# Modulation slabs between product groups, gates and branches weights-stationary, first norm by tile, and a scatter added from PSUM, in the first block of a two-block model

**Trace summary.** The page is one execution under the profiler, slowest core; times in us unless marked ns, Lnnn a source line. Parts: engine busy times, 40 slices in busy tenths (PEclk is TensorE's granted clock), DMA queues, the critical chain, the costliest instruction groups (busy, mean ns, idle before and its releaser), DMA issues.

```text
span 2475.5 us, 30968 instructions
## 1 busy us (share of the span) xinstructions
PE 2039.6 (82%) x13426; PEld 1068.5 (43%) x13426; DVE 664.7 (27%) x1539; ACT 412.0 (17%) x967; POOL 21.9 (1%) x42
## 2 busy tenths in 40 slices
PE   6998899898888888877989865667766599889987
PEld 4444554445433333333544431233332266556655
DVE  1030550045112222223342220221001325322532
ACT  2010620002111111001151110100000122222222
POOL 2000000000000000000000000000000000000000
PEclk8999999998999999998999977789898899999999
DMA  9127114721799999994312459999999922132220
GB/s 336 68 73 283 54 35 170 275 99 69 296 409 409 409 408 406 406 407 159 119 52 102 155 215 409 409 406 403 403 403 404 353 102 102 68 136 102 102 77 18
DMA packets 191206, 576.30 MB, mean 233 GB/s; under 512 B 7424, under 2 KB 16080, under 8 KB 191072
## 3 DMA queue, kind: packets, MB, share of 16 engines
q1 hardware_dynamic: 188096, 567.31, 59.6%
q0 software_dynamic: 2512, 6.84, 0.9%
q10 hardware_dynamic: 464, 0.16, 0.0%
HBM read 573.24 MB, written 1.05 MB: 232 GB/s over the span
## 4 chain that ended last, share of the span: by engine, by line
PE 40%; DMA 24%; issue 13%; PEld 10%; DVE 6%; PEldq 3%; ACT 3%; SPq 1%; DVEq 0%
DMA ring<-w_up_e 15%; PE ps L1038 6%; PE ps L667 6%; PEld ps L667 4%; DMA ring<-w_down_e 4%; PE ps L800 3%; PEldq L677 3%; PE ps L956 3%; PEld ps L987 3%; PE ps L757 2%; PE ps L1179 2%; DMA ring<-w_xkv 2%; PE ps L1046 2%; DMA ring<-w_in 1%; PE ps L450 1%
## 5 line engine op out<-in xcount | busy, mean ns | idle before, releaser
L956 PE MATMUL ps<-ring,reg_bc 128*32 128x512 f32 x3072 | 404.3, 664 | 161.6 <-DMA ring<-w_up_e 152.0
L667 PE MATMUL ps<-ring,reg_a 128*128 128x512 f32 (+1 forms) x928 | 393.8, 585 | 12.9 <-DMA ring<-w_in 8.1
L956 PEld LDWEIGHTS ps<-ring,reg_bc 128*32 128x32 f32 x3072 | 94.7, 116 | 446.5 <-DMA ring<-w_up_e 246.4
L667 PEld LDWEIGHTS ps<-ring,reg_a 128*128 128x128 f32 x928 | 176.6, 192 | 227.1 <-issue 215.0
L1975 DVE TENSOR_TENSOR reg_e<-ps,reg_e 128x512 f32<-128x512 f32 x48 | 33.0, 687 | 454.1 <-PE ps L928 454.1
L1038 PE MATMUL ps<-ring,reg_a 128*128 128x512 f32 (+2 forms) x448 | 145.9, 484 | 8.3 <-issue 5.4
L987 PE MATMUL ps<-ring,reg_bc 128*32 128x256 f32 x2048 | 117.1, 380 | 27.4 <-issue 23.2
L2019 DVE COPY reg_a<-ps 32x256 f32<-32x256 f32 x192 | 80.7, 420 | 193.8 <-PE ps L987 191.4
L1442 ACT ACTIVATE reg_bc<-ps 128x512 f32<-128x512 f32 x48 | 28.7, 597 | 609.7 <-PE ps L956 609.7
L1038 PEld LDWEIGHTS ps<-ring,reg_a 128*128 128x128 f32 x448 | 76.1, 194 | 74.2 <-issue 71.0
L987 PEld LDWEIGHTS ps<-ring,reg_bc 128*32 128x32 f32 x2048 | 70.0, 110 | 66.3 <-issue 29.1
(11 more groups left out here) (333 smaller groups left out, 2071.5 us busy)
## 6 DMA issues: line engine op xcount, KB each, us to landing
ring<-w_gate_e SPq DMA_DIRECT2D x128, 1024.0 KB, 12.4
ring<-w_up_e SPq DMA_DIRECT2D x128, 1024.0 KB, 15.2
ring<-w_down_e SPq DMA_DIRECT2D x64, 2048.0 KB, 16.1
ring<-w_in SPq DMA_DIRECT2D x34, 2048.0 KB, 9.2
ring<-w_ada SPq DMA_DIRECT2D x24, 2048.0 KB, 15.4
ring<-w_out SPq DMA_DIRECT2D x8, 2048.0 KB, 9.0
ring<-w_xkv SPq DMA_DIRECT2D x8, 1024.0 KB, 15.8
ring<-w_br_global SPq DMA_DIRECT2D x4, 1024.0 KB, 8.1
```

The source lines that it names most:

```text
L667: mm = pe.matmul(ps[b][:, c0:c1], lhs(t, k), w[:, k, c0:c1], start=(q == 0), stop=(q == len(chunks) - 1))
L956: mm = pe.matmul(ps[s][32 * j:32 * j + 32, :], XGT[:, s, 2 * q + k, e * CAP:(e + 1) * CAP], w[:, j // 2, k, (j % 2) * COL:(j % 2 + 1) * CO ...
```

**Starting point.**

| what | before |
|---|---|
| median of 3 runs | 2480.64 us (2479.21 to 2481.49) |
| profiled execution, its own time | 2477.32 us, span 2475.5 us |
| TensorE (PE) busy, granted clock | 2039.6 us (82%), 0.943 of full speed |
| VectorE (DVE), ScalarE (ACT) busy | 664.7 us (27%), 412.0 us (17%) |
| layer 0: start to experts, experts | 0 to 623 us, 623 to 1121 us |
| layer 1: start to experts, experts | 1121 to 1450 us, 1450 to 1970 us |
| turning M in layer 0, PE, line 767 | 4.0 us busy, 1.6 us idle before |
| one addition to `X` of the last scatter, DVE, line 1978 | 0.69 us |

**Task.**

```python
def gated_merge(gate_cols, f_mix, o_g, o_w, w_br_fourier, w_br_global, w_br_window, w_out):
    g = jax.nn.sigmoid(gate_cols).reshape(gate_cols.shape[:-1] + (N_BRANCH, D_MODEL))
    m = (g[..., 0, :] * (f_mix @ w_br_fourier)
         + g[..., 1, :] * (o_g @ w_br_global)
         + g[..., 2, :] * (o_w @ w_br_window))
    return m @ w_out
...
def first_block(x, c, ctx, c_ctx, w_ada, b_ada, norm1_g, w_in, ...):
...
    for l in range(DEPTH):                       # DEPTH = 2
        need_ctx = l < DEPTH - 1
        mod = silu_c @ w_ada[l] + b_ada[l]
        mod_c = silu_cc @ w_ada[l] + b_ada[l]
        sh1, sc1, g1, sh2, sc2, g2 = jnp.split(mod, 6, axis=-1)
        csh1, csc1, cg1, csh2, csc2, cg2 = jnp.split(mod_c, 6, axis=-1)
        h = modulate(rms_norm(x, norm1_g[l]), sh1, sc1)
        hc = modulate(rms_norm(xc, norm1_g[l]), csh1, csc1)
        y, yc = mixer_sublayer(h, hc, cos, sin, w_in[l], q_norm_g[l], k_norm_g[l], sink[l],
                               w_br_fourier[l], w_br_global[l], w_br_window[l], w_out[l], need_ctx)
        x = x + g1[:, None, :] * y
        h = modulate(rms_norm(x, norm2_g[l]), sh2, sc2)
        x = x + g2[:, None, :] * expert_choice_ffn(h, w_router[l], w_gate_e[l], w_up_e[l], w_down_e[l])
        if need_ctx:                             # the context takes the same two steps, in layer 0 alone
...
    return rms_norm(x, final_g)
```

**Patch.** The 20 modulation slabs are placed two between each two neighbouring slabs of the mixer, in layer 0; a product of one comes after an even product group, its turn after the next group. ScalarE does their copies and biases in place of VectorE. The Fourier steps go between the product groups of the second and third slab (`qkv`), the head turns between the gate groups of the second and third gate slab (layer 1: the third alone). Gates and branches take the weights as the stationary operand and 512 tokens (layer 1: 256) as the moving one, so M comes out turned (`MT`) and its turning is dropped. The first norm goes tile by tile; in layer 1 it starts between the last scatter pieces. The gate `GB` is multiplied in where the experts' rows leave PSUM, so that a scatter piece is one addition from PSUM. The order of the slabs, the products on TensorE and their callers:

```diff
-            if l == 0 and s:
-                plan += [("ada", 0, ada) for ada in range(*ADA_LATER[s - 1])]
-        plan += [("branch", l, 0)]
-        for s in range(3):
-            plan.append(("gate", l, 3 + s))
-            if l == 0:
-                plan += [("ada", 1, ada) for ada in range(4 * s, 4 * s + 4)]
-        plan += [("branch", l, 1)]
+        mixer = [("qkv", s) for s in range(3)] + [("gate", s) for s in range(3)] + [("branch", 0)]
+        mixer += [("gate", 3 + s) for s in range(3)] + [("branch", 1)]
+        for n, (kind, s) in enumerate(mixer):
+            if l == 0 and n:
+                plan += [("ada",) + divmod(ada, 12) for ada in (2 + 2 * n, 3 + 2 * n)]
+            plan.append((kind, l, s))
         plan += [("out", l, s) for s in range(2)]
         for e in range(E):
             plan += [("expert", l, 6 * e + s) for s in range(4)]
@@ -78,17 +72,32 @@
 
 
 
+OUT_BANK = [{(0, 2): 4, (0, 3): 5, (1, 2): 2, (1, 3): 3, (0, 0): 0, (0, 1): 1, (1, 0): 0, (1, 1): 1},
+            {(0, 0): 4, (0, 1): 5, (1, 0): 0, (1, 1): 1}]
...
+        def ada_product(n):
+
+            l, s = divmod(n, 12)
+            i = where[("ada", l, s)]
+            w = slab_view(i)
+            slab_wait(pe, i)
+            pe.wait_ge(*(at(f"ada_row@{l}", s) if s else at("ada_row@0", 12)))
             for k in range(KC):
...
+                for j in range(4):
+                    mm = pe.matmul(ps[6][32 * j:32 * j + 32, 0:P], CT[:, k, :],
+                                   w[:, k, j * P:j * P + P], start=(k == 0), stop=(k == KC - 1))
+            mm.then_inc(sem(f"ada_mm@{l}"), 1)
+            last_release(pe)
+
+        def ada_turn(n):
+
+            l, s = divmod(n, 12)
+            pe.wait_ge(*at(f"ada_row@{l}", s + 1))
+            pe.wait_ge(*(at(f"ada_done@{l}", s) if s else at("ada_done@0", 12)))
+            pe.transpose(ps[7][:, 0:P], diag[:, (n % 2) * P:(n % 2 + 1) * P], ident[:, :]
+                         ).then_inc(sem(f"ada_turned@{l}"), 1)
 
...
+        def gate_group(l, b, j, n):
+
+            i = where[("gate", l, b)]
+            w = slab_view(i)
+            slab_wait(pe, i)
+            bank_free(j)
+            for k in range(KC):
+                mm = pe.matmul(ps[j][:, 0:n], w[:, k, j * P:(j + 1) * P], HT[:, k, 0:n],
+                               start=(k == 0), stop=(k == KC - 1))
+            group_done(mm, f"gate@{l}", j)
+
+        def branch_groups(l, half, j, tokens):
+
+            i = where[("branch", l, half)]
+            w = slab_view(i)
+            slab_wait(pe, i)
+            for b, (k0, k1) in enumerate(((0, 2), (2, 6), (6, 8))):
+                n = (half * 4 + j) * 3 + b
+                if half and j * 3 + b < 4:
+                    pe.wait_ge(*at(f"gate@{l}_read{n % 4}", 6))
+                elif n >= 4:
+                    pe.wait_ge(*at(f"merge@{l}", n - 3))
+                for k in range(k0, k1):
+                    mm = pe.matmul(ps[n % 4][:, 0:tokens], w[:, k, j * P:(j + 1) * P], OT[:, k, 0:tokens],
+                                   start=(k == k0), stop=(k == k1 - 1))
+                mm.then_inc(sem(f"br@{l}"), 1)
+
...
+        def turn_heads(l, m):
+
+            c = (m + 6) % 8
+            if m == 0:
+                pe.wait_ge(*at(f"four@{l}_out", 4 if l == 0 else 2))
+                pe.wait_ge(*at(f"rope@{l}", 4))
+            if m >= 2:
+                pe.wait_ge(*at(f"qkt@{l}", m - 1))
+            for t in range(4 if l == 0 or c >= 6 else 2):
+                src0 = (256, 384, 512, 640, 1024, 1152, 768, 1280)[c]
+                mm = pe.transpose(ps[4 + m % 2][:, t * P:t * P + P], PROJ[:, t, src0:src0 + P], ident[:, :])
+            mm.then_inc(sem(f"qk_turned@{l}"), 1)
...
+                qkv_group(l, 0, 2)
+                qkv_group(l, 0, 3)
+            last_release(pe)
+            for s in (1, 2):
+                for t in range(4):
+                    qkv_group(l, s, t)
+                    if l == 0:
+                        ada = 2 + 2 * s + t // 2
+                        step = 2 * (s - 1) + t // 2
+                        if t % 2 == 0:
+                            ada_product(ada)
+                            fourier_tokens(0, step)
+                        else:
+                            ada_turn(ada)
+                            fourier_channels(0, step)
+                    elif s == 1 and t % 2 == 0:
+                        fourier_tokens(1, t // 2)
+                    elif s == 1:
+                        fourier_channels(1, t // 2)
+                last_release(pe)
+            for b in range(3):
+                for j in range(4):
+                    gate_group(l, b, j, tokens)
+                    if l == 0:
+                        ada = 8 + 2 * b + j // 2
+                        if j % 2 == 0:
+                            ada_product(ada)
+                        else:
+                            ada_turn(ada)
+                        if b:
+                            turn_heads(0, 4 * (b - 1) + j)
+                    elif b == 2:
+                        turn_heads(1, 2 * j)
+                        turn_heads(1, 2 * j + 1)
+                last_release(pe)
             pe.wait_ge(*at(f"qkt@{l}", 8))
-            for t in tiles:
-                pe.wait_ge(*at(f"gate@{l}_read{t}", 3))
...
             pe.wait_ge(*at(f"at@{l}_o_read", len(pairs)))
+            for j in range(4):
+                branch_groups(l, 0, j, tokens)
+                if l == 0 and j % 2 == 0:
+                    ada_product(14 + j // 2)
+                elif l == 0:
+                    ada_turn(14 + j // 2)
+            last_release(pe)
+            for b in range(3):
+                for j in range(4):
+                    if b == 0:
+                        pe.wait_ge(*at(f"merge@{l}", 9 + j))
+                    gate_group(l, 3 + b, j, tokens)
+                    if l == 0 and j % 2 == 0:
+                        ada_product(16 + 2 * b + j // 2)
+                    elif l == 0:
+                        ada_turn(16 + 2 * b + j // 2)
+                last_release(pe)
+            for j in range(4):
+                branch_groups(l, 1, j, tokens)
+                if l == 0 and j % 2 == 0:
+                    ada_product(22 + j // 2)
+                elif l == 0:
+                    ada_turn(22 + j // 2)
+            last_release(pe)
...
```

ScalarE and VectorE take these parts (`add_rows`, and the copy of the experts' rows):

```diff
...
+        def ada_row(n):
+            l, s = divmod(n, 12)
+            act.wait_ge(*at(f"ada_mm@{l}", s + 1))
+            act.wait_ge(*(at(f"ada_turned@{l}", s - 1) if s >= 2 else at("ada_turned@0", 11 + s)))
+            act.activation(diag[:, (n % 2) * P:(n % 2 + 1) * P], ps[6][:, 0:P], ACT.Copy).then_inc(sem(f"ada_row@{l}"), 1)
+
+        def ada_column(n):
+            l, s = divmod(n, 12)
+            act.wait_ge(*at(f"ada_turned@{l}", s + 1))
+            for j in range(4):
+                c = 4 * s + j
+                ins = act.activation(MODT[:, l, c, :], ps[7][:, 32 * j:32 * j + 2], ACT.Identity,
+                                     bias=vec0t[:, 64 * l + c:64 * l + c + 1])
+            ins.then_inc(sem(f"ada_done@{l}"), 1)
+
...
+        def heads_in(l, m):
+            c = (m + 6) % 8
+            act.wait_ge(*at(f"qk_turned@{l}", m + 1))
+            if c < 6:
+                n = 4 * P if l == 0 else 2 * P
+                ins = act.activation(QKT[:, c, 0:n], ps[4 + m % 2][:, 0:n], ACT.Copy, scale=0.125)
+            else:
+                for g in range(2):
+                    for half in range(2):
+                        ins = act.activation(QKT[64 * half:64 * half + 64, 6 + 2 * (c - 6) + g, :],
+                                             ps[4 + m % 2][64 * g:64 * g + 64, :], ACT.Copy)
+            ins.then_inc(sem(f"qkt@{l}"), 1)
 
...
-                    dve.tensor_tensor(YT[:, n % 2, :], ps[6 + n % 2][:, :], GB[:, s, cols], ALU.mult
+                    dve.tensor_tensor(X[:, 2 * s + t, cols], X[:, 2 * s + t, cols], ps[6 + n % 2][:, :], ALU.add
                                       ).then_inc(sem(f"y_read@{l}"), 1)
-                    dve.wait_ge(*at(f"y_read@{l}", m + 1))
-                    dve.tensor_tensor(X[:, 2 * s + t, cols], X[:, 2 * s + t, cols], YT[:, n % 2, :], ALU.add
-                                      ).then_inc(sem(f"x_add@{l}"), 1)
 
             def memory_gained():
...
-                        ins = dve.tensor_copy(OE[l][r:r + CAP, e // 4 % 2, s, j * SEQ:(j + 1) * SEQ],
-                                              ps[4 + s][CAP * j:CAP * (j + 1), 0:SEQ])
+                        ins = dve.tensor_tensor(OE[l][r:r + CAP, e // 4 % 2, s, j * SEQ:(j + 1) * SEQ],
+                                                ps[4 + s][CAP * j:CAP * (j + 1), 0:SEQ],
+                                                GB[CAP * j:CAP * (j + 1), s, j * SEQ:(j + 1) * SEQ], ALU.mult)
                     ins.then_inc(sem(f"oe@{l}"), 1)
...
+            if l == 0:
+                add_rows(E // 4 - 1, range(4))
+                n1_normed(1, 0)
```

(198 more changed lines are left out.)

298 lines of the change are left out of this document (120 added, 178 removed).

**Effect.** Change in run time: -2.5%.

| what | before | after |
|---|---|---|
| median | 2481.06 us (4 runs) | 2420.34 us (2417.31 to 2422.17, 4 runs) |
| ratio to before | | 0.9754, 95% interval 0.9737 to 0.9771 |
| profiled execution, its span | 2477.32 us, 2475.5 us | 2422.17 us, 2420.4 us |
| TensorE busy, granted clock | 2039.6 us, 0.943 | 2024.3 us, 0.949 |
| VectorE, ScalarE busy | 664.7 us, 412.0 us | 624.0 us, 437.5 us |

The kernel became 60.7 us faster. The two profiled executions are 55.1 us apart in their spans. Cut at the first product of each stage, the spans differ as follows; the differences add up to the 55.1 us, but for rounding.

The account below looks back on a forecast made before the run. Late weights pace the first block's expert stages, TensorE the mixers between them. Net gains of 18 us (layer 0), 16 (layer 1) and about 5 (first norm, last scatter) take 39 to 40 off 2480.6: 2441 us, 2418 to 2462 in 8 of 10.

Parts of the forecast that it names:

- The direction: Whole kernel: faster with chance 0.90, the same 0.05, slower 0.05.
- the wait for the heads: Layer 0, head turns after the second gate slab's first group: TensorE waits about 10 us for the rotated heads.
- the expert stages: First block's experts: late weights set the pace, their bytes unchanged; multiplying by the gate in the output copies hides behind them.
- the waits for slabs: Layer 0 mixer: each next slab lands late, 2 us in each of seven slabs, a loss of 14 us.
- the price of narrow matmuls: Layer 1: 256-column matmuls at 0.228 us against 0.219, 0.6 us in each of eight slabs, a loss of 5 us.
- 18 were forecast: Layer 0 net gain, 18 us: 42 us from filled idle time and M's turn, less about 10 and 14 of waits.
- 16 were: Layer 1 net gain, 16 us: 11 of idle time, 5.5 of additions, 5 of M's turn, less 5 for narrow matmuls.
- the start of layer 1: Eight last scatter pieces ahead of layer 1: one addition in place of two, 0.69 us each, gives 5.5 us.
- The turn of M: Turning M goes away: 4.0 us busy and 1.6 idle in layer 0, 5 us in layer 1.
- The prediction's slower case: Spread slabs as late as the old segments' slabs, some 12 us in each of eight stages: about 2505 us, slower 0.05.
- what a run of four cost: Layer 0 modulation segments: TensorE idles 8.8 us around them, which spreading products and steps between groups can fill.
- the first norm by tile and the last scatter of layer 1: These two changes together add about 5 us of gain.

**Why the prediction was too cautious.**

It forecast 2441 us, 40 us off, with 2418 as its lower bound; the change took off 60.7, to 2420.3 us. The direction, the wait for the heads and the expert stages were right; the waits for slabs and the price of narrow matmuls were mis-sized, and the clock behind a run and the norm by tile in layer 1 had no term. From the first product with `w_in` to the experts, layer 0 gained 26.1 us where 18 were forecast; layer 1, with its start, gained 29.0 where 16 were.

**Main cause of the gain.** Before, TensorE took the 20 later modulation slabs in five runs of four. Each run was a stage that waited for its slabs (8.5 us in the five), and behind four of them the next dense slab came late (11.3 us in the four). With these runs put back into the changed kernel, and all else left changed, it took 2450.5 us, 30.2 us more; 25.4 us of that stand in the trace at the first product with `w_out` of layer 0, and the rest came where nothing was undone. So 25 to 30 of the 60.7 us are the spreading. The next part is the start of layer 1: from the last expert of layer 0 to the first product with `w_in` the kernel took 27.0 us before and 11.2 after. With the norm taken as a whole behind the scatter again, this stretch took 20.8 us and the kernel 10.4 us more (its range, 2419.2 to 2432.9 us, reaches into that of the changed kernel, so the stretch is the evidence); with two VectorE operations for a scatter piece again, the stretch took 16.1 us and the kernel 9.8 more. The parts were each undone alone and need not add up. No run undid the placing of the Fourier steps, the new operand order of gates and branches, or the first norm by tile in layer 0.

**The turn of M** (the merged branches, turned on TensorE ahead of `w_out` before and formed turned after) was judged by the traces alone, no run undid it. Before, TensorE needed 10.9 us in layer 0 and 8.3 us in layer 1 from its last branch product to its first product with `w_out`; after, 0.26 us in each. The rows of the gate, formed there before, take 3.6 and 1.8 us between the first products with `w_out` now, so 13.3 us net. The prediction counted 5.6 and 5 us for it.

**Step that missed: waits for the next slab, forecast 14 us.** The prediction gave each next slab of the mixer a landing of 9.2 us and one more for the issue, against 8 us of work left, 2 us in each of seven slabs. In layer 0 the slabs behind the spread ones were waited for 1.1, 0.5, 0.7, 0.4 and 1.3 us, 4.0 us in all. SyncE's issue came 0.02 us behind the release, and from the issue to TensorE's first product with the slab it took 7.8 to 8.0 us for the three slabs of `w_in` behind the attention and 8.5 us for one ahead of it, with some 7.4 us of work left. The 9.2 us was a median over loads that also stood behind others: before, the slab of `w_in` behind the first run was issued 2.2 us behind a modulation slab that was still on its way, and took 12.2 us. The prediction's slower case does not follow from its own terms: 12 us in each of eight stages, 96 us for the 14 counted, make 2523 us and not 2505; with 4.0 us measured neither came near.

**Step that missed: what a run of four cost.** The prediction counted the idle time of TensorE alone. In the 6.9 us behind the first run the granted clock was 0.75, between its two levels (1.2 and 2.4 GHz), and the products of that slab took 29.43 us where those of a slab with no run ahead took 27.70. A quarter of 6.9 us is just the 1.7 us lost. So it was behind four of the five runs, with 29.2 to 29.4 us: 6.6 us together that no idle column shows. With the runs put back, the slabs behind two of them took 29.43 us again. TensorE had been busy in 8.80 of the 14.30 us of that run, at a clock of 1.00. Spread over the groups of the later gate and branch slabs, the same products left the clock at 1.00 (from 329.30 to 496.23 us). The Trainium skill, "TensorE: Matmul & The Clock Gate", section "What's actually happening", says that the lower clock is the default and that activity releases it; the trace agrees: the clock was 0.75 behind a stage of waits and 1.00 again in the rest of the dense slab.

**Step that missed: 256-column matmuls in layer 1, forecast 5 us.** The price per matmul was read from a group of the second block, 0.228 us. In the stage itself a slab of 64 matmuls of 256 columns, as the profile counts them, took 14.05 us after, one of 32 of 512 columns 13.97 us before: 0.08 us in each of eight slabs, 0.6 us. The rows of the two (branches of layer 1, first before, then after; busy us, mean ns):

```profile
L757 PE MATMUL ps<-ring,reg_d 128*128 128x512 f32 x64 | 28.0, 595 | 0.7 <-DVE reg_d L544 0.4 <-issue 0.3
```

```profile
L746 PE MATMUL ps<-reg_d,ring 128*128 128x256 f32 x128 | 28.1, 380 | 0.7 <-DVE reg_d L562 0.4 <-issue 0.3
```

Twice the weight loads cost next to nothing: one is busy for 190 ns, and a matmul of 256 columns follows the other after 219.5. The Trainium skill, "TensorE: Matmul & The Clock Gate", section "Step-by-step: what each phase is for", says that the next weights load while the current matmul runs; the trace agrees, as twice the loads added 0.08 us to a slab of 14 us.

**Step that missed: the start of layer 1, forecast 5.5 us for one addition in place of two.** That term was about right for the stretch (4.9 us measured with the second operation put back); but the norm by tile in layer 1 had no term of its own, only a share in 11 us of idle time expected back from that layer, and with it undone the stretch lost 9.6 us. The rest of layer 1, from its first product to its experts, took 13.3 us less. Of these, 2.6 us fell to the attention, whose products are the same in both kernels: the granted clock there was 0.90 before and 1.00 after (43.5 us; two of the other changed kernels took 44.8 us at 0.96). This clock had no term either.

**Right: the wait for the rotated heads, forecast 10 us.** The first head turn is now due some 10 us after the first gate slab ends, and the rotated heads come some 20 us after it; TensorE stood 10.3 us (L668 is a modulation product, L785 the head turn; after):

```profile
188.38 1.95 PE L668 MATMUL ps<-ring,ct 128*32 128x128 f32 x64
200.65 1.09 PE L785 MATMUL ps<-ident,reg_bc 128*128 128x128 f32 x4 [10.32 <-DVE reg_bc L1970]
```

The part of layer 0 from the first product with `w_in` to the attention gained nothing (222.3 us before, 223.6 after), with this wait in it and two more modulation slabs. With the head turns one slab later that part took 210.9 us and the kernel 2408.7 us, 11.7 us less: the wait, and the slower products behind it.

**About right: the first norm by tile and the last scatter of layer 1, forecast 5 us.** From the start to the first product with `w_in` it took 43.5 us before and 39.3 after (39.3 to 39.6 in all five changed kernels; in the profiled execution after, the first 8.7 us of products then ran at a clock of 0.80, where they ran at 1.00 before). From the last expert of layer 1 to the second block's first product it took 17.2 us before and 15.0 after, but 16.7 to 16.8 in three other kernels that have the single addition.

**Right: the expert stages.** They took 491.1 and 490.5 us in layer 0, and 507.6 and 507.7 us in layer 1: the multiplication by the gate in the copies cost nothing where the weights set the pace.

**What to carry to other kernels.**

A stage of small products whose weights have to be waited for costs more than its idle time: the dense stage behind it may start at the lower clock, so compare the same product ahead of it and behind it. Work put between the groups of a dense stage costs little more than its own products (2.2 us for a modulation slab here) as long as what it needs is ready at that place; the producer's last row in the old trace tells where the place is. Where a stage of waits goes away, look at the clock of the stage behind it too. Read the price of a matmul shape or of a load from rows of the same surroundings, not from a mean over mixed ones.

**What was not expected of the hardware.**

The clock fell behind a run of four slabs in which TensorE had been busy in 8.80 of 14.30 us and waited 2.70 us at the longest. In the wait of 10.3 us of the changed kernel it fell too, to 0.67 on average, and it was 0.82 over the products behind it (windows of after; us, busy of PE, its weight loads, DVE, ACT and POOL, then clock, DMA share, GB/s):

```profile
190.40:200.60 10.20, 0.00 (x0) 0.00 (x0) 9.57 (x22) 0.28 (x1) 0.00 (x0) 0.67 0.59 206
200.60:210.20 9.60, 9.55 (x26) 4.90 (x27) 0.00 (x0) 2.72 (x5) 0.00 (x0) 0.82 0.01 2
```
